# Transposes through rotating PSUM banks, and pooling chains of two chunks interleaved over VectorE and GpSimd

## What was changed

The transposes of `io_in`, of the decode keys in `attention` and of `final` take their bank from `ps_next` in place of `PST`. In `pool_mixer` the work of one chunk becomes a generator with a stop ahead of the shifted additions and one behind them. The chunks go in pairs: the odd chunk's normed rows and its additions on GpSimd are issued first, then the whole even chunk on VectorE, then the odd chunk's scaling and subtraction. No operation, operand size or transfer is added or taken away.

```diff
@@ io_in
             for half in range(2):
-                S.group('pe', [tr(PST[:, j * 128:(j + 1) * 128], xi[:, ...], ident)
-                               for j in range(4)], reads=[xik, 'cst'], writes=[PSTK])
+                ptt, ptk = ps_next()
+                S.group('pe', [tr(ptt[:, j * 128:(j + 1) * 128], xi[:, ...], ident)
+                               for j in range(4)], reads=[xik, 'cst'], writes=[ptk])
                 S.op('act', ... e.activation(xT[:, half * 4:half * 4 + 4, i * 128:(i + 1) * 128],
-                    PST[:].rearrange("p (j n) -> p j n", j=4), AF.Copy),
-                    reads=[PSTK], writes=[xk(i // 4)])
+                    ptt[:].rearrange("p (j n) -> p j n", j=4), AF.Copy),
+                    reads=[ptk], writes=[xk(i // 4)])
@@ attention, decode keys (for b, for mc, for half)
+                    ptt, ptk = ps_next()
-                    S.group('pe', [tr(PST[...], Kf[:, mc, ...], ident) for j in range(4)], reads=Kfk + ['cst'], writes=[PSTK])
+                    S.group('pe', [tr(ptt[...], Kf[:, mc, ...], ident) for j in range(4)], reads=Kfk + ['cst'], writes=[ptk])
                     S.op('act', ... KTs <- the bank ...)
@@ pool_mixer
         for t, (t0, n) in enumerate(TILES):
             rs, rsk = stats[t]
-            for kc in range(KC):
+            def chain(kc):
                 ...
                     cur, curk = hb, hbk
+                    yield
                     for step in range(g + 1):
                         ...
                         S.op(EA, lambda e, cur=cur, nx=nx: e.tensor_tensor(nx[:, v0:L], cur[:, v0:L], cur[:, v0 - sh:L - sh], ALU.add),
                              reads=curk, writes=nxk)
                         cur, curk = nx, nxk
+                    yield
                     if t == 0:
                     ...
+            for p_ in range(KC // 2):
+                ge, go = chain(2 * p_), chain(2 * p_ + 1)
+                next(go)
+                next(go)
+                for _ in ge:
+                    pass
+                for _ in go:
+                    pass
@@ final
                 for half in range(2):
+                    ptt, ptk = ps_next()
-                    S.group('pe', [tr(PST[...], yT[:, half * 4 + j, :], ident) for j in range(4)], reads=yTk + ['cst'], writes=[PSTK])
-                    S.op('act', ... e.activation(yo[:, half * 512:(half + 1) * 512], PST[:, :], AF.Copy), reads=[PSTK], writes=yok)
+                    S.group('pe', [tr(ptt[...], yT[:, half * 4 + j, :], ident) for j in range(4)], reads=yTk + ['cst'], writes=[ptk])
+                    S.op('act', ... e.activation(yo[:, half * 512:(half + 1) * 512], ptt[:, :], AF.Copy), reads=[ptk], writes=yok)
```

More of the change, by code:

```diff
@@ L386, in io_in @@
             for half in range(2):
-                S.group('pe', [tr(PST[:, j * 128:(j + 1) * 128], xi[:, (half * 4 + j) * 128:(half * 4 + j + 1) * 128], ident)
-                               for j in range(4)], reads=[xik, 'cst'], writes=[PSTK])
-                S.op('act', lambda e, half=half, i=i: e.activation(
+                ptt, ptk = ps_next()
+                S.group('pe', [tr(ptt[:, j * 128:(j + 1) * 128], xi[:, (half * 4 + j) * 128:(half * 4 + j + 1) * 128], ident)
+                               for j in range(4)], reads=[xik, 'cst'], writes=[ptk])
+                S.op('act', lambda e, half=half, i=i, ptt=ptt: e.activation(
                     xT[:, half * 4:half * 4 + 4, i * 128:(i + 1) * 128],
-                    PST[:].rearrange("p (j n) -> p j n", j=4), AF.Copy),
-                    reads=[PSTK], writes=[xk(i // 4)])
+                    ptt[:].rearrange("p (j n) -> p j n", j=4), AF.Copy),
+                    reads=[ptk], writes=[xk(i // 4)])
             if nn is not None and (i % 4 == 3 or i == 16):
@@ L798, in attention @@
                 for half in range(2):
[L799 to L803, removed]
+                    ptt, ptk = ps_next()
+                    S.group('pe', [tr(ptt[:, j * 128:(j + 1) * 128], Kf[:, mc, (half * 4 + j) * 128:(half * 4 + j + 1) * 128], ident)
+                                   for j in range(4)], reads=Kfk + ['cst'], writes=[ptk])
+                    S.op('act', lambda e, mc=mc, half=half, ptt=ptt: e.activation(
+                        KTs[:, half * 4:half * 4 + 4, mc * 128:(mc + 1) * 128], ptt[:].rearrange("p (j n) -> p j n", j=4), AF.Copy),
+                        reads=[ptk], writes=KTsk)
             for hd in range(4):
@@ L1114, in final @@
                 for half in range(2):
-                    S.group('pe', [tr(PST[:, j * 128:(j + 1) * 128], yT[:, half * 4 + j, :], ident) for j in range(4)],
-                            reads=yTk + ['cst'], writes=[PSTK])
-                    S.op('act', lambda e, half=half: e.activation(yo[:, half * 512:(half + 1) * 512], PST[:, :], AF.Copy), reads=[PSTK], writes=yok)
+                    ptt, ptk = ps_next()
+                    S.group('pe', [tr(ptt[:, j * 128:(j + 1) * 128], yT[:, half * 4 + j, :], ident) for j in range(4)],
+                            reads=yTk + ['cst'], writes=[ptk])
+                    S.op('act', lambda e, half=half, ptt=ptt: e.activation(yo[:, half * 512:(half + 1) * 512], ptt[:, :], AF.Copy), reads=[ptk], writes=yok)
                 S.dma('sp', y_d[c0:c0 + 128, :] if t < 4 else ys_d, yo[:], reads=yok)
```

## What the kernel has to compute

```python
def pool_mixer(h, pos, buf, w_group, scale):
    ext = jnp.concatenate([buf, h], axis=1)                  # 15 earlier rows, then the rows of now
    cs = cumulative sum of ext over time, with a zero in front
    for gi, w in enumerate((2, 4, 8, 16)):                   # 4 groups of 256 channels
        sl = slice(gi * 256, (gi + 1) * 256)
        win_sum = cs[:, P+1:P+L+1, sl] - cs[:, P+1-w:P+L+1-w, sl]
        outs.append(win_sum / minimum(pos + 1, w))
    pooled = concatenate(outs) - h
    return einsum('blgc,gcd->blgd', pooled, w_group) * scale, ext[:, -P:]

def cross_attn(h, k, v, wq, wo):                             # 4 heads, 256 memory tokens
    q = h @ wq
    p = softmax(q @ k^T / 16)
    return (p @ v) @ wo

# trunk, per layer: x += mixer(rmsnorm(x)); x += cross_attn(rmsnorm(x)); x += conv_ffn(rmsnorm(x))
# at the end: y = rmsnorm(x) * norm_final
```

## The kernel as it stood

| what | value |
|---|---|
| time, median of 3 runs | 4225.59 us (4219.88 to 4301.54) |
| profiled execution, time | 4229.79 us |
| its span, slowest core | 4228.7 us |
| spans of the 8 cores | 4193.3 to 4228.7 us |
| busy: TensorE matmul, VectorE, ScalarE, GpSimd | 2730.7, 2133.7, 1283.1, 427.6 us |
| stretch 0 to 110 us (`io_in`): granted clock, DMA share | 0.72, 0.60 |
| stretch 1600 to 1760 us (keys of layer 0): granted clock, DMA share | 0.51, 0.41 |
| stretch 2600 to 2880 us (`pool_mixer`): VectorE busy, GpSimd busy | 148.74, 55.41 us |
| stretch 4130 to 4229 us (`final`): granted clock, DMA share | 0.55, 0.23 |

### Profiler output for the unedited kernel

The page is one execution under the profiler, slowest core; times in us unless marked ns, Lnnn a source line. Parts: engine busy times, 40 slices in busy tenths (PEclk is TensorE's granted clock), DMA queues, the critical chain, the costliest instruction groups (busy, mean ns, idle before and its releaser), DMA issues.

```text
span 4228.7 us, 46353 instructions; the slowest of 8 cores (4193.3 to 4228.7 us)
## 1 busy us (share of the span) xinstructions
PE 2730.7 (65%) x12979; PEld 1270.6 (30%) x13180; DVE 2133.7 (50%) x4670; ACT 1283.1 (30%) x1899; POOL 427.6 (10%) x449
## 2 busy tenths in 40 slices
PE   4774775765664885367888872214875278888864
PEld 2331331322231433233333331002333233333322
DVE  1554454554554231048787872551330078877754
ACT  3332432332333332123333322111432033323224
POOL 0001001001001000112112211111000112211100
PEclk7896886876775995579999975556985589878865
DMA  6007007026007303642012100006003802221002
GB/s 131 18 25 192 20 30 191 11 84 137 11 17 194 66 1 110 124 73 31 8 24 31 16 6 17 0 5 115 1 30 130 137 11 31 31 31 16 1 6 86
DMA packets 130559, 231.98 MB, mean 55 GB/s; under 512 B 7497, under 2 KB 68297, under 8 KB 130292
## 3 DMA queue, kind: packets, MB, share of 16 engines
q0 software_dynamic: 86000, 119.84, 16.3%
q1 hardware_dynamic: 44308, 109.16, 8.3%
HBM read 264.37 MB, written 51.34 MB: 75 GB/s over the span
## 4 chain that ended last, share of the span: by engine, by line
PE 34%; DVE 33%; issue 11%; DMA 10%; ACT 9%; POOL 1%; DVEq 1%; ACTq 0%; SPq 0%; POOLq 0%
PE ps L301 28%; PE ps L304 6%; DVE sb_xT L445 3%; DVE cG L873 3%; DVE cA L873 3%; DVE cA L875 3%; DVE cG L875 3%; DVE sb_hT L356 2%; ACT sq L346 2%; DMA Vs<-cmv 2%; ACT KTs L801 2%; DMA S0f<-sret 2%; DMA rss<-S0f 2%; DMA wsl<-w_in 1%; DVEq L103 1%
## 5 line engine op out<-in xcount | busy, mean ns | idle before, releaser
L301 PE MATMUL ps<-sb_hT,wsl 128*128 128x512 bf16 (+1 forms) x4703 | 971.8, 367 | 66.5 <-DMA wsl<-w_in 38.2
L301 PEld LDWEIGHTS ps<-sb_hT,wsl 128*128 128x128 bf16 x4800 | 457.2, 104 | 570.2 <-issue 196.6
L445 DVE TENSOR_TENSOR sb_xT<-ps,sb_xT 128x512 f32<-128x512 f32 (+1 forms) x720 | 440.4, 612 | 362.7 <-PE ps L301 302.9
L301 PE MATMUL ps<-mT,wsl 128*128 128x512 bf16 (+1 forms) x1742 | 454.6, 409 | 217.2 <-DVE haloP L882 174.1
L933 POOL TENSOR_TENSOR mT<-cA,sgt 128x512 bf16<-128x512 f32 (+1 forms) x220 | 243.3, 1106 | 1169.9 <-ACT sgt L932 541.3
L301 PEld LDWEIGHTS ps<-mT,wsl 128*128 128x128 bf16 x1760 | 164.7, 108 | 495.2 <-issue 422.6
L866 ACT ACTIVATE cA<-ps,sb_vec 128x512 f32<-128x512 f32 (+1 forms) x220 | 156.9, 713 | 473.3 <-PE ps L301 336.1
L356 DVE SCALAR_TENSOR_TENSOR sb_hT<-sb_xT,sb_vec,rstd 128x512 bf16<-128x512 f32 (+2 forms) x232 | 141.2, 609 | 259.5 <-ACT rstd L350 237.1
L301 PE MATMUL ps<-wsl,sb_hT 128*128 128x512 bf16 x1063 | 247.2, 386 | 18.2 <-DVE tb L523 14.3
L932 ACT ACTIVATE sgt<-cG 128x512 f32<-128x512 f32 (+1 forms) x220 | 123.9, 563 | 370.5 <-DVE cG L880 242.6
L301 PE MATMUL ps<-sq,sb_cstb 128*128 128x512 bf16 (+2 forms) x322 | 105.9, 503 | 179.4 <-ACT sq L346 166.9
(11 more groups left out here) (170 smaller groups left out, 3503.6 us busy)
## 6 DMA issues: line engine op xcount, KB each, us to landing
S0f<-sret SPq DMA_DIRECT2D x64, 512.0 KB
rss<-S0f POOLq DMA_DIRECT2D x64, 512.0 KB, 5.5
Kf<-cmk SPq DMA_DIRECT2D x32, 1024.0 KB
wsl<-wup POOLq DMA_DIRECT2D x20, 1024.0 KB, 17.0
Vs<-cmv POOLq DMA_DIRECT2D x32, 512.0 KB, 6.4
wsl<-wdn POOLq DMA_DIRECT2D x10, 1024.0 KB, 22.5
xin<-x SPq DMA_DIRECT2D x16, 512.0 KB
wsl<-w_in POOLq DMA_DIRECT2D x8, 1024.0 KB, 20.3
```

Source lines behind the costliest of these rows:

```text
L301: return lambda e: e.matmul(out, lhsT, rhs, start=start, stop=stop)
L445: S.op('dve', lambda e: e.tensor_tensor(xT[:, dc, t0:t0 + n], pt[:, 0:n], xT[:, dc, t0:t0 + n], ALU.add), reads=[pk, xk(t)], writes=[xk(t)])
```

## On the chip

Run time went down by 4.1%.

The changed kernel takes 4054.76 us (median of 10 runs), the kernel before 4230.57 us in the same session (median of 10): a ratio of 0.9587, 95% interval 0.9569 to 0.9605, faster by 4.1%.

A forecast was written before the change was run, and what follows sets the result against it. The changed stages were taken as bound by a round trip through one buffer, not by an engine; keys 90, mixer 45, x 22 and y 18 us sum to 175, so 4225 - 175 = 4050 us, range 4005 to 4110.

The forecast's parts named there:

- The keys: Key transposes, both layers: 84.2 us of copy waits and about 0.2 us of fill per group go, saving 90 us.
- The loads of the keys: Key stages: with DMA engines 41% busy, a stage shortened by 40% should still be fed, perhaps with a few waits.
- The pool mixer: Pool mixer: the even chunk fills VectorE's 35.4 and 11.9 us waits for GpSimd, less mutual SBUF cost, saving 45 us.
- Reading x: Transposes of x: 29.9 us of waits, but DMA is 60% busy and the norm's chain stays, saving 22 us.
- Writing y: Transposes for y: TensorE's 28.6 us wait for the copy goes, VectorE becomes the limit, saving 18 us.
- The sum: Whole kernel: the four stages follow one another on the chain, so 175 us are saved, 4225 to 4050 us.
- way to no change: Keys and x save nothing (memory limit), nor the mixer (GpSimd and VectorE slow each other): about 4207 us; within 2%, 0.07.

## Review

### Why the prediction was right in its sum and wrong in two terms

**Main cause.** The kernel became 4.1% faster mainly because TensorE's transposes no longer wait for ScalarE to empty a single PSUM bank, and because TensorE's granted clock in the key stages rose with that, from 0.50 to 0.75. The two stages that transpose the cached keys fell from about 131 us to about 74 us each, 114 us of the 173 us that the median span lost; with the keys' banks rotated and nothing else changed, the kernel took 4098.06 us against 4211.7 to 4219.56 us before.

**The keys: right mechanism, too small by 24 us.** The prediction counted 84.2 us of waits and about 0.2 us of fill for each of 96 groups, put a ceiling of 100 us on both layers, and took off 10 us for loads that would be late: 90 us. Measured: 114 us. The ceiling was worked out from durations at the granted clock of the kernel before, 1.2 GHz through the whole stage, and it is about right for that clock: after the change, two sequences follow each other 4.95 us apart where TensorE runs at 1.2 GHz and no load is late, and 16 of these are 79 us, 52 us less than 131 per stage and 104 us for both. The step that failed is that the clock was taken as fixed, while it answers to the pauses that the change removes. After the change the mean granted clock of the stage is 0.75, and at 2.4 GHz two sequences follow each other 3.94 us apart. From a sequence's first transpose to its first score matmul 4.55 us pass at 1.2 GHz and 3.54 us at 2.4 GHz; what the 32 sequences of both stages stayed below 4.55 us adds up to 19.5 us on core 2 (17.1 to 21.5 us on cores 0 to 3). So about 20 of the 24 us are the clock's. That the pauses kept the clock down is shown by the run that left the single bank in place and only filled the pauses with matmuls of no use: its clock was 0.98 and its key stages took 103.7 and 103.4 us in place of 131.4 and 131.2.

The Trainium skill, page "TensorE: Matmul & The Clock Gate", section "A second HAM failure mode: psum-queue depth-cycling", says of bf16 matmuls of 512 columns that short idle moments between their groups, as banks are cycled, make the clock go back and forth between its two levels. The float32 transposes of the stage after the change show that too (stretches at 0.50 and at 1.00), while before, with a pause of 0.84 to 0.89 us behind each group of 1.09 us, the clock stayed at 0.50. The same page of the Trainium skill, section "Part 4: PE-mode transpose", says that the full clock does not engage for transposes. Here the measurement decides otherwise: in the 1 us from 1588.00 (core 2, after) TensorE ran 12 float32 transposes and nothing else at a granted clock of 1.00, and the clock first rose in that stage (0.88 in the half microsecond from 1565.00) when TensorE had stood idle for 5.17 us and then run nothing but 16 transposes.

**The loads of the keys: right.** The DMA share of 0.41 was read as room for a stage shortened by 40%, with a few waits; it was shortened by 43%, and the share rose to 0.68 in layer 0. Inside the two stages TensorE waited 9.0 us for key loads (core 2), and 10 us had been taken off for them.

**The pool mixer: right mechanism, half the size.** The prediction took 35.4 and 11.9 us in which VectorE waited for GpSimd's additions and a little more for the decode tile (9.7 us, so 57 us in all), expected the even chunk to fill them, and took something off for what the two engines cost each other in SBUF: 45 us. The waits did go to zero, but VectorE's same 293 instructions took 179.9 us in place of 145.4: 57 less 34.5 leaves 22.5, and 21.3 us were measured. The step that failed is the size of the mutual cost: 34.5 us of the 57, where a forecast of 45 leaves it 12 at most. Before, the two engines had hardly run at the same time in this stage (GpSimd was busy for 52.2 us and VectorE waited 57 us for it), so the kernel before had no row of it. Afterwards a normed chunk took 1.63 us beside a GpSimd addition and 0.744 us without one. Two runs show that GpSimd's running is the cause and not the new order: with its additions in the prompt tiles cut from about 520 columns to 16, the rest of the sums left out, the stage took 216.1 us and VectorE was busy for 148.84 us; with all additions on VectorE and GpSimd idle the stage took 246.2 us, the same as with both engines (247.1). For these instructions, then, running side by side was worth nothing over doing all on one engine. All on VectorE means 30.5 us of additions more for it (175.9 us busy in place of 145.4) and none of the 57 us of waits; the stage came out 22.2 us shorter than before, and 21.3 us shorter with both engines. The Trainium skill, page "SBUF — State Buffer", section "Who interferes with whom", says that a VectorE instruction with two inputs in SBUF contends with a GpSimd instruction that reads SBUF, for a pair of ports that only one of them can hold at a time. The additions, multiplications and subtractions of these chunks all have two such inputs, and the rows agree: the multiplication of 1.63 us ended 0.55 us after the GpSimd addition of 1.06 us beside which it had started.

**Reading x: 22 us forecast, 19 measured.** The wait for the copy (29.9 us) went, but the wait for the x loads rose from 9.9 to 27.9 us, 18 us where the prediction had held back 8 for a busy DMA. The transposes themselves got shorter, from 33.4 to 22.6 us busy, for which the prediction had no term. So the number came close partly by luck; how the 19 us divide was not tested.

**Writing y: 18 us forecast, 16 measured.** The prediction said that VectorE would become the limit, and it did: TensorE's wait for the copy (28.6 us) turned into a wait of 20.2 us for VectorE's normed rows, while VectorE's wait for TensorE fell from 24.1 to 10.8 us.

**The sum** came out at 4054.76 us against 4050 us because the keys gave 24 us more and the mixer 24 us less than forecast; those two errors have different causes, and that they cancelled is luck. The prediction's way to no change was that eight cores reading keys together already get all that memory gives; it fell with the key stages, where the rate of a core rose from 126 to 220 GB/s. Its other half, that GpSimd and VectorE would slow each other until the mixer saves nothing, was true for 34.5 of 57 us.

### What to carry to other kernels

When a wait between TensorE and another engine repeats all through a stage (here every 1.98 us), read the granted clock of that stretch too: removing the wait can also bring the clock back, and a count made at the low clock is then too small. Before work is moved to run on GpSimd beside VectorE, look in the trace for a place where instructions of these kinds already overlap, and price the overlap by that; a wait for GpSimd that goes away can come back as longer VectorE instructions, which no table of waits shows. A trial with all the work on VectorE tells what the second engine is worth.

### What the runs showed of the hardware that was not expected

- With the single bank kept, adding 128 matmuls of no use to each key stage made it 28 us shorter: the granted clock went from 0.50 to 0.98.
- VectorE and GpSimd, both with float32 operands in SBUF, held each other up so far that the pool mixer took no less time with two engines (247.1 us) than with VectorE alone (246.2 us). Even a copy of 15 columns on VectorE took 0.84 us in place of 0.17 beside a GpSimd addition.
- With all additions on VectorE the stretch from the mixer's last matmul to the first key transpose of layer 1 took 272.2 us (median) in place of 281.6; with GpSimd's additions only cut short it took 282.5. GpSimd also issues the weight loads: in the changed kernel those of the memory keys and values go out only once its last addition is done, as these rows of core 2 show (stage end 2737.0); with all additions on VectorE they had gone out before the mixer, and TensorE's longest wait for the memory rows behind the mixer fell from 20.7 to 12.3 us. That the earlier loads are the whole reason for the 9 us was not tested.

```profile
2734.24 0.88 POOL L164 DMA_DIRECT2D wsl<-wk  x1
2735.11 1.77 POOL L164 DMA_DIRECT2D wsl<-wv  x2
```
